# Weights stored by panels of 8 KB per partition, a later norm of the memory and an earlier load of the first group's norms

## The edit

All weight matrices come in one input `wall` of 44 panels, each 128 partitions x 4096 float32, and go to one scratch `wb` of 48 panels, each 128 x 4096 bf16; the host lays them out. A panel load has one contiguous run of 8 KB per partition where it had eight of 1 KB. The order of the cast transfers is by panel, each of a whole panel where it was half of two panels. The norm of the memory is taken by VectorE, nine units after its load, where it was by ScalarE one unit after. The first loads of the first post group are issued after the fourth panel of xp, where it was at its end. The diff, cut:

```diff
-    w_in = din("w_in", [D, DIN])
...
+    wall = din("wall", [44, 128, 4096])
...
+    wb = dscr("wb", [48, 128, 4096])
+    wb_in, wb_ba, wb_bs, wb_out, wb_xq = (0, 14), (14, 2), (16, 2), (18, 2), (20, 2)
+    wb_xo, wb_xkv, wb_ff1, wb_ff2, wM, wVW = (22, 2), (24, 4), (28, 8), (36, 2), (44, 2), (46, 2)
...
-            rm = (r0 + r1) // 2
-            r0, r1 = ((r0, rm), (rm, r1))[half]
-            dma("pool", dst[r0:r1, c0:c1], src[r0:r1, c0:c1], rd, [b], "c_" + name)
...
+        cast_list = list(range(24, 28)) + list(range(20, 24)) + list(range(6, 14)) + list(range(14, 20))
         for i in range(4):
+            cast_list += [28 + 2 * i, 29 + 2 * i, 36 + 2 * i, 37 + 2 * i]
...
+                dma("pool", wb[n], wall[n], [mark], [cast_bufs[n]], f"cast{len(cast_list) % 4}")
...
-                dma("sp", wp[s][:], wb_[kg * 1024:(kg + 1) * 1024, cg * 512:(cg + 1) * 512].rearrange(
-                    "(kc p) c -> p kc c", p=128), [src_b], [b_wp[s]], f"wp{s}")
+                dma("sp", wp[s][:].rearrange("p k c -> p (k c)"), wb[n], [src_b], [b_wp[s]], f"wp{s}")
...
             for b in range(2):
                 dma("sp", h[:, b, :], memd[b * 128:(b + 1) * 128, :], [], [b_h[b]], f"h{b}")
-                xpc.append(norm_chain(h[:, b, :], [b_h[b]], 0, True))
+
+            def chains():
+                for b in range(2):
+                    xpc.append(norm_chain(h[:, b, :], [b_h[b]], 0, False))
+
+            later(9, chains)
...
                 free_panel()
+            nxt_pre()
             transpose8(SV[:, 0:1024], b_S, WsT[:].rearrange("p g i -> p (g i)"), [b_WsT])
...
-            dma("sp", wM.rearrange("(k p) c -> p k c", p=128), Mst, b_G, [b_wM], "wM")
+            for cg in range(2):
+                dma("sp", wb[44 + cg].rearrange("p (k c) -> p k c", c=512), Mst[:, :, cg * 512:(cg + 1) * 512], b_G,
+                    [b_wM], "wM")
...
             flags["xprep"] = True
-            nxt_pre()
             pump_panels()
...
-                dma("sp", tf.rearrange("p (k c) -> p k c", c=512),
-                    w_in[hf * 512:(hf + 1) * 512, cg * 512:(cg + 1) * 512].rearrange("(k p) c -> p k c", p=128),
-                    [], b_t, f"stg{sl}")
+                dma("sp", tf, wall[n][:, hf * 2048:(hf + 1) * 2048], [], b_t, f"stg{sl}")
...
-                    dma("sp", wb_in[:, cg * 512:(cg + 1) * 512].rearrange("(k p) c -> p k c", p=128), wp[s][:],
-                        [b_wp[s]], [cast_bufs[key]], f"wst{s}")
+                    cast_bufs[n] = Buf(f"cast{n}")
+                    dma("sp", wb[n], wp[s][:].rearrange("p k c -> p (k c)"), [b_wp[s]], [cast_bufs[n]], f"wst{s}")
```

More of the change, by code:

```diff
@@ L395, in build_program @@
         cast_bufs = {}
-        def cast(name, src, dst, r0, r1, c0, c1, half, rd):
-            b = cast_bufs.setdefault(name, Buf("cast_" + name))
-            rm = (r0 + r1) // 2
-            r0, r1 = ((r0, rm), (rm, r1))[half]
-            dma("pool", dst[r0:r1, c0:c1], src[r0:r1, c0:c1], rd, [b], "c_" + name)
[L403 to L409, removed]
+        cast_list = list(range(24, 28)) + list(range(20, 24)) + list(range(6, 14)) + list(range(14, 20))
         for i in range(4):
-            cast_list.append((f"ff1{i}", w_ff1, wb_ff1, 0, D, i * 1024, (i + 1) * 1024))
-            cast_list.append((f"ff2{i}", w_ff2, wb_ff2, i * 1024, (i + 1) * 1024, 0, D))
-        cast_list = [c + (half,) for c in cast_list for half in range(2)]
+            cast_list += [28 + 2 * i, 29 + 2 * i, 36 + 2 * i, 37 + 2 * i]
         def emit_cast():
@@ L420, in emit_cast, with pan @@
                 P.ops[-1].writes.append(mark)
-                cast(*cast_list.pop(0), [mark])
+                n = cast_list.pop(0)
+                cast_bufs[n] = Buf(f"cast{n}")
+                dma("pool", wb[n], wall[n], [mark], [cast_bufs[n]], f"cast{len(cast_list) % 4}")
         b_wM = Buf("wM")
         b_wVW = Buf("wVW")
-        def pan(wb, key, kg, cg):
-            return (wb, key, kg, cg)
+        def pan(w, kg, cg):
+            return w[0] + kg * w[1] + cg
         def win(cg):
-            return pan(wb_in, f"in{cg}" if cg < 6 else f"inb{cg // 2}", 0, cg)
+            return cg
         P1_PANELS = [win(4), win(3), win(5), win(2), win(1), win(0)]
-        XP_PANELS = [pan(wb_xkv, "xkv0", 0, 0), pan(wb_xkv, "xkv0", 0, 1), pan(wb_xkv, "xkv1", 0, 2),
-                     pan(wb_xkv, "xkv1", 0, 3), pan(wb_xq, "xq", 0, 0), pan(wb_xq, "xq", 0, 1),
-                     pan(wb_xo, "xo", 0, 0), pan(wb_xo, "xo", 0, 1)]
+        XP_PANELS = [pan(wb_xkv, 0, 0), pan(wb_xkv, 0, 1), pan(wb_xkv, 0, 2),
+                     pan(wb_xkv, 0, 3), pan(wb_xq, 0, 0), pan(wb_xq, 0, 1),
+                     pan(wb_xo, 0, 0), pan(wb_xo, 0, 1)]
         POST_PANELS = [win(6), win(7), win(8), win(9), win(10), win(11), win(12), win(13)]
         for cg in range(2):
-            POST_PANELS += [pan(wb_ba, "ba", 0, cg), pan(wb_bs, "bs", 0, cg)]
-        for wb_, k_ in ((wb_out, "out"), (wM, "M"), (wVW, "VW")):
-            POST_PANELS += [pan(wb_, k_, 0, 0), pan(wb_, k_, 0, 1)]
+            POST_PANELS += [pan(wb_ba, 0, cg), pan(wb_bs, 0, cg)]
+        for wb_ in (wb_out, wM, wVW):
+            POST_PANELS += [pan(wb_, 0, 0), pan(wb_, 0, 1)]
         for half in range(2):
@@ L443, in build_program @@
                 cg = half * 4 + cgl
-                POST_PANELS.append(pan(wb_ff1, f"ff1{cg // 2}", 0, cg))
+                POST_PANELS.append(pan(wb_ff1, 0, cg))
             for cg in range(2):
@@ L447, in build_program @@
                     kg = half * 2 + kgl
-                    POST_PANELS.append(pan(wb_ff2, f"ff2{kg}", kg, cg))
+                    POST_PANELS.append(pan(wb_ff2, kg, cg))
         panels = []
@@ L460, in pump_panels @@
                     continue
[L461 to L468, removed]
+                n = panels[wst["loaded"]]
+                src_b = {44: b_wM, 45: b_wM, 46: b_wVW, 47: b_wVW}.get(n) or cast_bufs.get(n)
+                if src_b is None or n >= 44 and not flags["xprep"]:
                     return
@@ L836, in xprep_body @@
                 free_panel()
-            dma("sp", wVW.rearrange("(k p) c -> p k c", p=128), VWst, b_h, [b_wVW], "wVW")
+            for cg in range(2):
+                dma("sp", wb[46 + cg].rearrange("p (k c) -> p k c", c=512), VWst[:, :, cg * 512:(cg + 1) * 512], b_h,
+                    [b_wVW], "wVW")
             flags["xprep"] = True
-            nxt_pre()
             pump_panels()
@@ L919, in post_body @@
             for cg in range(2):
-                sa = take(pan(wb_ba, "ba", 0, cg))
-                ss = take(pan(wb_bs, "bs", 0, cg))
+                sa = take(pan(wb_ba, 0, cg))
+                ss = take(pan(wb_bs, 0, cg))
                 for ctl in range(4):
@@ L990, in post_body @@
             ch = {}
-            s2 = [take(pan(wb_out, "out", 0, cg)) for cg in range(2)]
+            s2 = [take(pan(wb_out, 0, cg)) for cg in range(2)]
             for z in blocks(s2, lambda s, b, cg: tok_unit(s, b, cg, lambda b, kc: mergedT[:, kc, b * 128:(b + 1) * 128],
@@ L995, in post_body @@
                 yield z
-            s2 = [take(pan(wM, "M", 0, cg)) for cg in range(2)]
+            s2 = [take(pan(wM, 0, cg)) for cg in range(2)]
             for z in blocks(s2, score_unit, {0: lambda: Tn(3), 1: lambda: Tp(0), 2: lambda: Tp(1), 3: lambda: Tp(2)}):
@@ L999, in post_body @@
             ch = {}
-            s2 = [take(pan(wVW, "VW", 0, cg)) for cg in range(2)]
+            s2 = [take(pan(wVW, 0, cg)) for cg in range(2)]
             for z in blocks(s2, lambda s, b, cg: tok_unit(s, b, cg, lambda b, kc: PTx[:, b, kc, :],
@@ L1004, in post_body @@
                 yield z
-            s = take(pan(wb_ff1, "ff10", 0, 0))
+            s = take(pan(wb_ff1, 0, 0))
             for b in range(4):
@@ L1023, in post_body @@
                     cg = half * 4 + cgl
-                    s = take(pan(wb_ff1, f"ff1{cg // 2}", 0, cg))
+                    s = take(pan(wb_ff1, 0, cg))
                     for ctl in range(4):
@@ L1033, in post_body @@
                 for cg in range(2):
-                    s2 = [take(pan(wb_ff2, f"ff2{half * 2 + kgl}", half * 2 + kgl, cg)) for kgl in range(2)]
+                    s2 = [take(pan(wb_ff2, half * 2 + kgl, cg)) for kgl in range(2)]
                     for b in range(4):
@@ L1214, in stage_panel @@
         def stage_panel(i):
-            _, key, _, cg = P1_PANELS[i]
+            n = P1_PANELS[i]
             s = wst["loaded"] % NWP
@@ L1235, in back @@
                 def back():
-                    cast_bufs[key] = Buf("cast_" + key)
-                    dma("sp", wb_in[:, cg * 512:(cg + 1) * 512].rearrange("(k p) c -> p k c", p=128), wp[s][:],
-                        [b_wp[s]], [cast_bufs[key]], f"wst{s}")
+                    cast_bufs[n] = Buf(f"cast{n}")
+                    dma("sp", wb[n], wp[s][:].rearrange("p k c -> p (k c)"), [b_wp[s]], [cast_bufs[n]], f"wst{s}")
                 later(3, back)
@@ L1436, with panels @@
```

(8 more changed lines are left out.)

## The computation

```python
n = rms_norm(h, g_mix)
q, k, v, z, g = split(n @ w_in)                  # w_in 1024 x 7168
a = rms_norm(diff_attention(rope(q), rope(k), v, lam), g_subln) * 0.8
sgo = spatial_gate(gelu(z), sg_ln_g, sg_ln_b, sg_w, sg_b)
g_a, g_s = split(sigmoid(g))
h = h + (g_a * (a @ w_branch_attn) + g_s * (sgo @ w_branch_sg)) @ w_out
h = h + cross_attention(rms_norm(h, g_xa), rms_norm(mem, g_mem), w_xq, w_xkv, w_xo)   # mem 256 x 1024
h = h + square(relu(rms_norm(h, g_ffn) @ w_ff1)) @ w_ff2
y = rms_norm(h, g_final)
```

## Where the time went without the edit

| what | value |
|---|---|
| time, three runs | 5454.47, 5452.78, 4981.02 us |
| profiled execution, its own time | 4984.68 us |
| its span on the slowest core | 4983.1 us |
| TensorE matmul busy | 4425.1 us (89%) |
| ScalarE busy | 2654.8 us (53%) |
| VectorE busy | 1994.1 us (40%) |
| chain that ended last | PE 70%, DVE 9%, issue 6%, ACT 6%, SPq 5%, DMA 4% |
| transfers | 724.42 MB in 520878 packets, 145 GB/s |
| panels from w_ff scratch | 128 x 1024 KB, 6.3 us from issue to landing |
| panels from w_in scratch | 106 x 1024 KB, 8.5 us from issue to landing |

### Its profile

How to read it: one execution, slowest core, us unless ns; L and a number is a source line. 1 busy time by engine, 2 the same in 40 slices (tenths; PEclk the granted TensorE clock), 3 DMA queues, 4 the chain that set the end, 5 groups by cost and what they waited for, 6 DMA issues and landing times.

```text
span 4983.1 us, 98226 instructions; the slowest of 8 cores (4947.1 to 4983.1 us)
## 1 busy us (share of the span) xinstructions
PE 4425.1 (89%) x35377; PEld 2356.0 (47%) x35704; DVE 1994.1 (40%) x3502; ACT 2654.8 (53%) x3778; POOL 267.4 (5%) x362
## 2 busy tenths in 40 slices
PE   6658779778779889998999999899999999999998
PEld 2324434444446445445544554454455455455444
DVE  4655544433433243344334333423332443343353
ACT  2315445555548465556656655665565566566231
POOL 0000000011111000000001000000000000000000
PEclk9879899899899999999999999999999999999999
DMA  9776686886654433543453345345334434543444
GB/s 275 182 161 165 165 175 147 179 161 168 149 163 147 149 115 109 173 128 101 130 165 113 109 140 160 94 133 170 115 104 134 163 114 126 167 136 99 157 145 131
DMA packets 520878, 724.42 MB, mean 145 GB/s; under 512 B 23321, under 2 KB 385177, under 8 KB 517786
## 3 DMA queue, kind: packets, MB, share of 16 engines
q1 hardware_dynamic: 508986, 678.27, 45.0%
q0 software_dynamic: 11424, 39.85, 6.2%
HBM read 671.23 MB, written 126.48 MB: 160 GB/s over the span
## 4 chain that ended last, share of the span: by engine, by line
PE 70%; DVE 9%; issue 6%; ACT 6%; SPq 5%; DMA 4%; DVEq 0%; POOL 0%; ACTq 0%; POOLq 0%
PE ps L360 70%; SPq L357 5%; ACT PT L367 4%; DMA nTd<-G 1%; DVE T L370 1%; DVE o L370 1%; DMA y<-h 1%; DVE sm L578 1%; DVE sm L577 1%; DVE h L370 1%; DVE t L370 1%; DMA mergedT<-w_in 1%; DVE nb L381 1%; ACT U L367 0%; DVE oraw L385 0%
## 5 line engine op out<-in xcount | busy, mean ns | idle before, releaser
L367 ACT ACTIVATE PT<-ps 128x1024 bf16<-128x1024 f32 (+3 forms) x2304 | 2057.5, 952 | 948.8 <-PE ps L360 944.4
L360 PE MATMUL ps<-Vc,PT 128*128 128x129 bf16 x16896 | 1188.7, 222 | 22.0 <-POOL PT L370 7.0
L360 PEld LDWEIGHTS ps<-Vc,PT 128*128 128x128 bf16 x16896 | 976.1, 98 | 446.9 <-issue 435.8
L360 PE MATMUL ps<-wp,G 128*128 128x512 bf16 x2918 | 704.7, 391 | 164.2 <-DVE G L385 139.9
L360 PE MATMUL ps<-nT,wp 128*128 128x512 bf16 (+2 forms) x4480 | 830.9, 340 | 21.1 <-DMA nT<-nTd 18.0
L360 PE MATMUL ps<-QTh,Kc 64*128 64x512 bf16 (+3 forms) x4608 | 705.1, 369 | 125.2 <-ACT PT L367 104.1
L360 PEld LDWEIGHTS ps<-nT,wp 128*128 128x128 bf16 x4480 | 388.4, 98 | 375.1 <-issue 26.7
L360 PEld LDWEIGHTS ps<-wp,G 128*128 128x128 bf16 x3072 | 296.4, 100 | 488.6 <-issue 191.8
L360 PEld LDWEIGHTS ps<-QTh,Kc 64*128 64x128 bf16 x4608 | 162.0, 94 | 584.0 <-issue 559.1
L360 PE MATMUL ps<-G,wp 128*128 128x512 bf16 x1536 | 373.2, 390 | 57.4 <-DVE T L370 21.9
L370 POOL TENSOR_TENSOR PT<-PT,mask_s 128x256 bf16<-128x256 bf16 x320 | 245.2, 779 | 3197.0 <-ACT PT L367 3195.5
(11 more groups left out here) (99 smaller groups left out, 2683.2 us busy)
## 6 DMA issues: line engine op xcount, KB each, us to landing
wp<-wb_ff SPq DMA_DIRECT2D x128, 1024.0 KB, 6.3
wp<-wb_in SPq DMA_DIRECT2D x106, 1024.0 KB, 8.5
Vc<-Vs SPq DMA_DIRECT2D x288, 258.0 KB, 3.0
Kc<-Kt SPq DMA_DIRECT2D x288, 256.0 KB, 3.7
h<-xp SPq DMA_DIRECT2D x96, 512.0 KB, 7.7
Vs<-SV SPq DMA_DIRECT2D x16, 1032.0 KB, 17.7
wb_ff<-w_ff POOLq DMA_DIRECT2D x16, 1024.0 KB, 17.5
wp<-wb_ba SPq DMA_DIRECT2D x16, 1024.0 KB, 5.5
```

Of the source, the lines that this page charges most:

```text
L360: P.op("pe", lambda e: e.matmul(out, lhsT, rhs, start=start, stop=stop, skip_group_check=True), reads=rd, writes=wr)
L367: P.op("act", lambda e: e.activation(out=out, in_=in_, func=func, **kw), reads=rd, writes=wr)
```

## Forecast, written ahead of the run

The prediction saw two single stalls at the projection stage's handover and DMA traffic in the first 1500 us, where TensorE is least busy. 4981 - 20 - 16 - 35 = 4910 us, range 4820 to 4965 us.

## On the chip

Faster: a run takes 0.84% less time than it did.

The changed kernel takes 4942.76 us and the kernel before 4992.93 us, each the median of its five runs. Two of the five runs of each kernel show a lower granted clock on the cores of one die or both, and such runs are left out of all comparisons in this document. The ratio of the remaining times is 0.9916, with a 95% interval of 0.9892 to 0.994, so the change is worth 0.84%, about 42 us of 4981.

What follows compares the result with a forecast made beforehand.

Steps and rivals of the forecast that it cites:

- The two moves: Where the projection stage hands over: TensorE's waits for an exponential (20 us) and the first group's norms (16 us) go, together 36 us.
- The layout: First 1500 us: panels in 8 KB pieces may clear the queue faster; a quarter of 140 us counted, 35 us.
- a queue cleared faster gives these waits back: Projection stage, seven waits of copies into G for the store of norms: up to 140 us can come back.
- nothing fixed to save: DMA queue: packets seem to cost by their bytes, 95 ns for 1.74 KB and 64 ns for 1.24 KB.
- Slower, by panels landing late: Late projection stage: 8 KB pieces spread worse over 16 engines, seven waits double, about 5085 us; slower by over 2%: chance 0.04.

## Review

### Why the prediction was right in its time and wrong in one of its terms

**The two moves: right, and the main cause.** The gain of about 42 us (0.84%) comes from the two moves: put into the old kernel with nothing else, they took 38 us off (30 to 47 us by the interval of the ratio, 0.9906 to 0.994). The prediction had counted 36 us for them: 20 us for the memory's norm, because ScalarE's queue held a square of the memory ahead of the exponentials, and 16 us for the first group's norms, loaded a stage sooner. In the traces the longest wait of TensorE for an exponential between 1380 and 1700 us was 20.2 to 23.4 us on the eight cores and is at most 0.5 us after, and the wait for the norms, 17.4 to 19.1 us, is gone. Both waits went as forecast, and the size was right. Whether the first went by the later start of the norm or by its change of engine was not tried.

**The layout: the term was too big.** The prediction counted 35 us, a quarter of the 140 us in which copies into G (the tile of transposed norms that the projection reads) waited for the store of norms out of G. The layout alone measured 10 us (ratio 0.998, 0.9953 to 1.0006), not clear of nothing. This term makes up most of the difference between the forecast gain of 71 us and the measured 42; the time still fell within the range, which left room for a layout worth nothing. The waits for the store went from 135.1 to 125.3 us with the layout alone and to 129.4 us with the whole change, means of eight cores.

The step that failed is that a queue cleared faster gives these waits back. The first store of norms in a group is the one waited for. From the start of its block's copy to its issue it took 131.4 us before, summed over the seven places (from the traces, mean of eight cores), and 106.2 us after the change: SyncE did reach it sooner. But from issue to landing the seven stores took 66.5 us before and 86.0 us after, so that copy to landing came to 197.9 and 192.2 us. Why they land later was not tried.

Nor did the copies need to wait. A copy waited for a store that it does not depend on, because the four stores of a group share a semaphore and the wait is for its newest count. With a semaphore for each store, in the same layout and with copy to landing still at 192.4 us, the waits of the copies for the store vanished, the projection stage ended 89 us sooner and the kernel took 4840.02 and 4849.86 us, 2% less than the changed kernel's 4942.76. Not all of the 129 us came back, for VectorE then waited 36.5 to 45.6 us for frames. Part of that can be a full queue, and part a second false wait, of SyncE for the store of norms before the next one (71.0 to 78.6 us, where the changed kernel had 11.0 to 15.8); the two were not told apart.

**Packets: "nothing fixed to save" was wrong too, though it costs little.** The prediction took it that packets cost by their bytes alone. Behind 1700 us the queue carried 418.19 MB in 336635 packets at 41.9%, and after the change 420.01 MB in 108524 packets at 38.7%. That is (0.419 - 0.387) x 3200 us x 16 engines / (336635 - 108524) = 7.2 ns for each packet saved; between the kernel with the moves alone and that with the layout alone it is 8.2 ns (42.4% and 38.7%, 340663 and 109287 packets). Both are estimates, of one profiled execution each. The prediction had compared the first 130 us with the later stages, two stretches that differ in much besides the packets' size. Here the page "DMA: Bandwidth & Descriptors" of the Trainium skill bears on it: its section "Why small descriptors are slow (HBM only)" gives a fixed overhead of about 3 cycles per packet over one beat per 32 bytes. Estimated from it, 1 KB costs 35 cycles and 8 KB 259, so the panels would take 7.5% less. The runs agree in kind and show more: all of the queue's traffic took 8% less time (41.9 to 38.7%), and the panels, 253 loads of 1024 KB in that stretch before, are only some 63% of its bytes.

**Why the lighter queue bought so little behind the projection.** No wait of TensorE for a panel was listed before, so faster panels had nothing to shorten there. From the first matmul on the attention's output to the end the mean over the cores is 3255.8 us before and 3246.8 us after; with the layout alone it is 3250.3, with the moves alone 3252.6. These 9 us or less are no more than the 11 us by which the cores of the changed kernel differ (3241.5 to 3252.8).

**Slower, by panels landing late: it did not happen.** The prediction's way to 5085 us was that pieces into one partition spread worse over the engines. Panels land 5.9 us after issue in the median, where the two big kinds took 6.3 and 8.5 us, and the waits for the store did not double: 129.4 us in the mean where they were 135.1.

### What to carry to other kernels

A wait that a profile puts down to a transfer need not be for a transfer that the instruction needs. Before a queue is made faster, look at whether the instruction reads or overwrites what that transfer touches, and at the semaphore it waits on. Where a program waits for the newest count of a semaphore, transfers that are in flight together and guard different slots want one each. Then look for the wait that takes the old one's place, here SyncE's of up to 78.6 us. And in this case a single stall whose cause the chain of waits names (data asked for too late, or an in-order queue with the waiting instruction ahead of others) was priced well by its length, 36 us for 38; a share of a wait behind a queue was not, 35 us for 10.

### What was not expected

The false wait was the longest entry among VectorE's waits in the projection stage, 129 us in 7 places in the mean of the cores, and a changed semaphore name took 89 us off that stage. The Trainium skill, in "DMA: Bandwidth & Descriptors", section "Why a DMA increments its semaphore by 16 and not by 1", asks for "One semaphore per in-flight slot, not one per stream", for correctness. The run shows that the shared one also costs time where a program guards itself by waiting for the newest count.

Stores of 128 KB held up the issuing queue far longer than their bytes would. At the boundary shown above, four query stores took 16.32 us to issue on SyncE, with the DMA share of that stretch (690 to 730 us on core 0) at 0.98; at its 223 GB/s their 512 KB would move in an estimated 2.4 us. The layout eased this without curing it: to 1500 us all query stores together took 137.8 us to issue before and 85.2 us after the change, means of eight cores. They land later, though: 14.8 us after issue in the median of the slowest core, where it was 9.5. What fills the queue there was not tried apart, nor was the layout's worth once the false wait is gone.
